# One program block for three stages, prefetched output weights, a scan, and the own value tiles as TensorE's first work

**Profiler page.** The page is one execution under the profiler, slowest core; times in us unless marked ns, Lnnn a source line. Parts: engine busy times, 40 slices in busy tenths (PEclk is TensorE's granted clock), DMA queues, the critical chain, the costliest instruction groups (busy, mean ns, idle before and its releaser), DMA issues. The chain is left out here.

```text
span 532.0 us, 8944 instructions; the slowest of 8 cores (524.5 to 532.0 us)
## 1 busy us (share of the span) xinstructions
PE 498.2 (94%) x3809; PEld 437.7 (82%) x3809; DVE 254.5 (48%) x454; ACT 151.8 (29%) x257; POOL 21.1 (4%) x28
## 2 busy tenths in 40 slices
PE   2999999999999979989999799998789999999998
PEld 1788988888886958868889689784689999999997
DVE  3878654446236779515454452393113117635300
ACT  4742230051122881124234222433003112431100
POOL 0000000000000000020000410210000000000000
PEclk9999999999999979999999999899989999999999
DMA  7940080004003622048425999763488999865981
GB/s 209 334 128 0 15 299 24 1 1 159 0 1 114 206 86 73 22 145 257 170 78 158 299 323 285 244 239 120 100 269 310 289 290 304 277 248 195 307 301 57
DMA packets 19454, 92.28 MB, mean 173 GB/s; under 512 B 4008, under 2 KB 5680, under 8 KB 10968
## 3 DMA queue, kind: packets, MB, share of 16 engines
q1 hardware_dynamic: 17064, 74.81, 42.8%
q0 software_dynamic: 2352, 16.91, 10.1%
HBM read 90.07 MB, written 1.64 MB: 172 GB/s over the span
## 5 line engine op out<-in xcount | busy, mean ns | idle before, releaser
L211 PE MATMUL psum<-h,weights 128*128 128x132 f32 x768 | 87.7, 276 | 0.7 <-DVE normed L1787 0.7
L211 PEld LDWEIGHTS psum<-h,weights 128*128 128x128 f32 x768 | 86.9, 190 | 0.8 <-DVE normed L1787 0.8
L362 PE MATMUL psum<-w_high,h_high 128*128 128x512 f32 x168 | 68.3, 406 | 11.5 <-DVE w_low_v L711 11.5
L211 PE MATMUL psum<-h_own,weights 128*128 128x132 f32 x640 | 76.5, 278 | 1.9 <-ACT fv_t L550 0.6
L211 PEld LDWEIGHTS psum<-h_own,weights 128*128 128x128 f32 x640 | 73.5, 190 | 3.9 <-issue 0.9
L364 PE MATMUL psum<-w_high,h_low 128*128 128x512 f32 x168 | 67.1, 400 | 0.0
L362 PEld LDWEIGHTS psum<-w_high,h_high 128*128 128x128 f32 x168 | 32.1, 191 | 19.1 <-issue 10.4
L363 PE MATMUL psum<-w_low,h_high 128*128 128x512 f32 x112 | 43.9, 392 | 0.0
L364 PEld LDWEIGHTS psum<-w_high,h_low 128*128 128x128 f32 x168 | 31.9, 190 | 7.7
L1787 DVE TENSOR_TENSOR normed<-psum,rs 128x132 f32<-128x132 f32 x48 | 14.2, 296 | 44.3 <-PE psum L211 42.5
L211 PE MATMUL psum<-m,weights 128*128 128x132 f32 x256 | 29.0, 276 | 0.0
(11 more groups left out here) (331 smaller groups left out, 693.6 us busy)
## 6 DMA issues: line engine op xcount, KB each, us to landing
weights<-group SPq DMA_DIRECT2D x50, 1024.0 KB, 5.5
weights<-group SPq DMA_DIRECT2D x8, 768.0 KB, 11.3
x_again<-x_before SPq DMA_DIRECT2D x7, 512.0 KB, 7.7
scratch<-x_before_t SPq DMA_DIRECT2D x6, 512.0 KB, 9.9
weights<-group SPq DMA_DIRECT2D x4, 512.0 KB, 9.4
k_dec<-x_own_t SPq DMA_DIRECT2D x1, 528.0 KB, 11.8
x_own<-x_own_t SPq DMA_DIRECT2D x1, 528.0 KB, 4.0
scratch<-x_before_t SPq DMA_DIRECT2D x2, 256.0 KB, 5.5
```

The lines of the kernel that those rows point to most:

```text
L211: mm = pe.matmul(out[:, 0:NO], w[:, k, P * i:P * i + P], rhs[:, k, :], start=(k == 0), stop=(k == rows - 1))
L362: pe.matmul(banks.one(use), h_high[:, k, tokens], w_high[:, k, :], start=(k == 0), stop=False)
```

**Timings so far.**

| | before |
|---|---|
| time, median of 3 runs | 534.31 us (533.43 to 567.1) |
| the profiled execution's own time | 534.47 us |
| its span on the slowest core | 532.0 us |
| TensorE busy | 498.2 us, 94% |
| VectorE / ScalarE / GpSimd busy | 254.5 / 151.8 / 21.1 us |
| bytes moved | 92.28 MB, mean 173 GB/s |
| granted clock of TensorE, mean | 0.981 (slowest core) |
| TensorE busy in 0 to 10 us | 0.00 us |
| TensorE busy in 190 to 200 us, clock | 6.39 us, 0.66 |
| TensorE busy in 375 to 390 us, clock | 11.02 us, 0.89 |
| data rate in 390 to 420 us | 287 GB/s |

**Reference program.**

```python
# layer 0: forgetting attention and retention, one output projection
h = rms_norm(x, g_norm)
fq, fk, fv, ff, fg, rq, rk, rv, rg = split(h @ w_in)      # 1024 -> 5128 columns
fq, fk = rms_norm(fq, g_q), rms_norm(fk, g_k)             # by head of 64
logf = log_sigmoid(ff + b_f); c = cumsum(logf)
a = softmax(fq @ fk.T * 64**-0.5 + c_q - c_k, causal) @ fv * silu(fg)
r = layer_norm(retention(rope(rq), rope(rk), rv)) * silu(rg)
x = x + concat(a, r) @ w_out                              # 1536 -> 1024
# layer 1: gMLP with a causal 128x128 mix over the tokens of a chunk
u, v, gate = split(rms_norm(x) @ w_in_odd)                # 1024 -> 3 * 2048
v = layer_norm(gelu(v))
x = x + (gelu(u) * mix(v) * silu(gate)) @ w_out_odd       # 2048 -> 1024
```

**Patch.** One block holds all three stages, and each engine runs its three parts without a meeting. The own value tiles (`fv`) become TensorE's first products: they take own tokens times the gain, without the norm, while the weights land in four parts, and VectorE multiplies the norm in when it takes them. The own tokens are loaded ahead of the first chunk's. Exp and Ln of the forget gate move behind the squares of query and key. The suffix sum of ten doubling adds is one scan. The scores of the first two heads come before the last retention sum, and the select products use 64 rows for each head of a pair. Three of the eight output weight blocks have places of their own outside the ring, and are loaded once the retention rows are normalised; own tokens for the residual are loaded in the second stage; the squares of layer 1's norm are added on VectorE ahead of one matmul. Lines that are only indented otherwise are left out.

```diff
+APART = (G_EO + 4, G_EO + 5, G_EO + 6)
+SLOTS_OF = [... if g < G_EO else (SLOTS + APART.index(g),) if g in APART
+            else ((g - G_EO + 2 - sum(f < g for f in APART)) % SLOTS,) for g in range(len(GROUPS))]
...
+        def scores(pe, c):
+            for h in heads:
+                pe.matmul(banks.one(("s", h), 2 * BANK)[:, SEQ - P:SEQ], ident[:], causal[:], start=True, ...)
...
+                    pe.matmul(banks.one(("s", h), 2 * BANK)[:, cols], fq_own[rows, c, :], k_t[rows, c, cols], ...)
...
+                    mm = pe.matmul(banks.one(("s", h), 2 * BANK)[:, cols], sel[rows, h, :], bias[rows, cols],
+                                   start=False, stop=True, skip_group_check=True)
...
-        project(nc, a, S, tensors, e)
+        first = project(nc, a, S, tensors, e)
         e.m_t = sb("m_t", [P, KM, NO])
-        attend(nc, a, S, tensors, e)
-        finish(nc, a, S, tensors, e)
+        second = attend(nc, a, S, tensors, e)
+        third = finish(nc, a, S, tensors, e)
+        with nc.Block() as block:
+            @block.tensor
+            def _(pe):
+                first[0](pe)
+                second[0](pe)
+                third[0](pe)
...
 # project, tensor
+            for i in range(HP):
+                banks.open(pe, ("fv", (G_FV, i)), 4 + i)
+            for k in range(KD):
+                if k % 2 == 0:
+                    pe.wait_ge(e.first_landed[k // 2], 16)
+                if k % (KD // 2) == 0:
+                    pe.wait_ge(own_scaled, 1 + k // (KD // 2))
+                for i in range(HP):
+                    mm = pe.matmul(banks.one(("fv", (G_FV, i)), NO), e.weights(G_FV)[:, k, P * i:P * i + P], h_own[:, k, :],
+                                   start=(k == 0), stop=(k == KD - 1))
...
-                pe.wait_ge(own_ready, KD)
-                e.own_tile(pe, G_FV, "fv", 0, h_own)
...
+                if k == KD - 2:
+                    pe.wait_ge(bias_ready, 6)
+                    pe.wait_ge(fq_ready, 4)
+                    pe.wait_ge(fk_ready, 3)
+                    banks.wait_read(pe, ("k_turned", NP - 1))
+                    e.scores(pe, 0)
 # project, sync
-                load_x_half(0)
+            load_own_half(0)
                 e.load_first(sp, 0)
-                load_x_half(1)
+            load_own_half(1)
                 e.load_first(sp, 1)
                 e.load_first(sp, 2)
-                load_x(1)
+            load_x_half(0)
                 e.load_first(sp, 3)
-                sp.dma_start(x_own, a["x_own_t"]).then_inc(own_landed, 16)
+            load_x_half(1)
+            load_x(1)
 # project, scalar
-                act.wait_ge(ab_ready, 1)
-                act_steps.did(act.activation(ab, ab, ACT.Exp))
-                act_steps.wait(act)
-                act.activation(ab, ab, ACT.Ln, bias=e.one[0:H, :]).then_inc(ln_ready, 1)
...
                 act.activation(qk_sq[:, 1], fk_t[:], ACT.Square).then_inc(qk_squared, 1)
+            act.wait_ge(ab_ready, 1)
+            act_steps.did(act.activation(ab, ab, ACT.Exp))
+            act_steps.wait(act)
+            act.activation(ab, ab, ACT.Ln, bias=e.one[0:H, :]).then_inc(ln_ready, 1)
 # project, vector
+                dve.tensor_tensor(h_own[:, part, :], x_own[:, part, :],
+                                  g_own[:, part].unsqueeze(2).broadcast_to([P, KD // 2, NO]), ALU.mult).then_inc(own_scaled, 1)
...
+                        dve.tensor_tensor(fv_t[:, i, :], banks.one(use, NO), own_rs, ALU.mult).then_inc(banks.free(use), 1)
...
-                far = 1
-                while far < SEQ:
-                    dve_steps.wait(dve)
-                    dve_steps.did(dve.tensor_tensor(later_f[:, 0:SEQ - far], later_f[:, 0:SEQ - far],
-                                                    later_f[:, far:SEQ], ALU.add))
-                    far *= 2
+            later = log_f[:, SEQ - 1:0:-1]
+            dve_steps.did(dve.tensor_tensor_scan(later_f[:, SEQ - 2::-1], later, later, 0.0, ALU.add, ALU.min))
 # attend, sync
-                for g in range(G_EO, G_EO + SLOTS):
+            for g in (G_EO, G_EO + 1):
                     e.load_weights(sp, g)
+            banks.wait_written(sp, ("v_nat_new", 1))
+            sp.wait_ge(q_ready, 2)
+            e.load_own(sp)
                 sp.wait_ge(e.stored, 16 * e.n_stored[0])
+            sp.wait_ge(o_normed, 3)
+            for g in APART[:2]:
+                e.load_weights(sp, g)
+            for g in (G_EO + 2, G_EO + 3, APART[2]):
+                e.load_weights(sp, g)
 # finish, tensor
-                    if i >= 2:
-                        sum_squares(i - 2)
-                sum_squares(KD - 2)
                 e.own_tile(pe, G_V, "v1", 0, h1, 4, h1_ready)
-                sum_squares(KD - 1)
+            banks.open(pe, "x1_ss", 4)
+            pe.wait_ge(x1_summed, 1)
+            pe.matmul(banks.one("x1_ss", NO), e.ones[:], x1_sum[:], start=True, stop=True).then_inc(banks.full("x1_ss"), 1)
 # finish, sync
-                sp.dma_start(x_own[:], a["x_own_t"]).then_inc(own_landed, 16)
-                sp.dma_start(g_odd[:], a["norm_odd_t"]).then_inc(own_landed, 16)
...
-                for g in range(G_EO + SLOTS, len(GROUPS)):
+            for g in range(APART[2] + 1, len(GROUPS)):
                     e.load_weights(sp, g)
```

More of the change, by code:

```diff
@@ L154, in build @@
         eps, one = sb("eps", [P, 1]), sb("one", [P, 1])
-        w_landed = [S(f"weights{i}_landed") for i in range(SLOTS)]
+        w_landed = [S(f"weights{i}_landed") for i in range(SLOTS + len(APART))]
         first_landed = [S(f"first_weights{i}_landed") for i in range(4)]
@@ L160, in weights @@
             _, _, rows, cols = GROUPS[g]
+            if g in APART:
+                return e.apart[APART.index(g)][:].rearrange("p (k c) -> p k c", k=rows)
             at = SLOT * SLOTS_OF[g][0]
@@ L1120, in _ @@
-                for c in range(HP):
-                    mm = pe.matmul(out[0:DL, SROWS * c:SROWS * c + SROWS], k_rot[:, c, P:NO], q_pad[:, c, :, P:NO],
-                                   start=(c == 0), stop=True, skip_group_check=True)
-                mm.then_inc(banks.full("scores_new"), 1)
-                own(G_RG + 1, "rg", 0)
-                for use in ("k_nat", "k_nat_new", ("v_nat", 0), ("v_nat", 1), ("v_nat_new", 0), ("v_nat_new", 1)):
-                    banks.wait_read(pe, use)
@@ L1128, in _ @@
-                for use, k_, v_ in (("add", k_nat, v_nat), ("add_new", k_nat_new[:], v_nat_new[:])):
-                    out = e.single(pe, use)
-                    for h in range(H):
-                        c, at = h // 2, DK * (h % 2)
-                        mm = pe.matmul(out[at:at + DK, P * c:P * c + P], k_[:, c, at:at + DK], v_[:, h, :],
-                                       start=(h < 2), stop=True, skip_group_check=True)
-                    mm.then_inc(banks.full(use), 1)
-                turn_past(2)
@@ L1157, in _ @@
-                mm.then_inc(banks.full("out_new"), 1)
-                turn_past(3)
-                score_past(2)
-                def sums(name, src, ready, first=0, last=3):
-                    flat = src.rearrange("p h t -> p (h t)")
-                    pe.wait_ge(ready, 1)
-                    for i in range(first, last):
-                        use = (name, i)
-                        out = e.single(pe, use)
-                        pe.matmul(out[:, 0:third], mean_of[:], flat[:, third * i:third * i + third], start=True,
-                                  stop=True).then_inc(banks.full(use), 1)
@@ L1241, in _ @@
-                retention_part(0, 5)
-                out = e.single(pe, "o_new_t")
-                banks.wait_read(pe, "past_o")
-                pe.wait_ge(fold_ready, 1)
-                for c in range(HP):
-                    rows = slice(SROWS * c, SROWS * c + SROWS)
-                    mm = pe.matmul(out[:, rows], o_new[:, P * c:P * c + P], fold_over[:, rows], start=(c == 0), stop=True,
-                                   skip_group_check=True)
-                mm.then_inc(banks.full("o_new_t"), 1)
@@ new lines, in tensor @@
+            banks.wait_read(pe, ("rk_own", (G_RK, 3)))
+            partner("k", e.rk_t, 6)
+            turn_values("v_nat", P, slice(0, P))
+            partner("q", rq_t, 2)
+            turn_values("v_nat_new", DL, slice(P, NO))
+            out = e.single(pe, "new_sums")
+            banks.wait_read(pe, "f_new")
+            pe.matmul(out[0:DL, 0:H], neg_upto[:], f_new[:], start=True, stop=True).then_inc(banks.full("new_sums"), 1)
+            turn_past(0)
+            own(G_RG, "rg", 3)
+            pe.wait_ge(k_ready, 2)
@@ new lines, in tensor @@
+            for use, rows, cols in (("k_nat", P, slice(0, P)), ("k_nat_new", DL, slice(P, NO))):
+                out = e.single(pe, use)
+                for c in range(HP):
+                    mm = pe.transpose(out[0:rows, P * c:P * c + P], k_dec[:, c, cols], e.ident[:])
+                mm.then_inc(banks.full(use), 1)
+            turn_past(1)
```

(133 more changed lines are left out.)

2363 lines of the change are left out of this document (1156 added, 1207 removed).

**After the run.** The kernel now needs 3.7% less time.

The changed kernel took 514.62 us (median of 4 runs, 513.03 to 515.67), the kernel before 533.87 us on the same chip: a ratio of 0.963, 95% interval 0.960 to 0.967, so 19.3 us or 3.7% faster. In some executions the cores of one half of the chip, or of both, are granted a lower clock and the time is longer; the ratios leave these out, the medians count them. The span of the slowest core fell from 532.0 to 513.7 us.

What follows compares the result with a forecast made beforehand. TensorE was taken to bound the kernel, busy 498.2 of 532.0 us. Gains of 3 + 5 + 1.4 + 9.2 + 2.5 = 21 us, less 3 us for new waits, gave 18 us: about 516 us, range 510 to 524.

Steps and rivals of the forecast that it cites:

- the allowance: Output layer: 3 us taken off the summed gains for waits on weights that appear once TensorE comes sooner.
- The second border and the output weights: Waits for own tokens (3.68 us) and output weights (2.15 us), with slow instructions behind each, go: 9.2 us together.
- one sum product in place of eight: One sum matmul replacing eight on TensorE saves 1.5 us.
- The squares ahead of Exp and Ln: Squares of query and key first, ahead of two table loads: TensorE's 3.61 us wait and slow running go, 5 us.
- The first border: TensorE's wait at the first border goes, 1.43 us, entered in the sum as 1.4.
- The select products with half the rows: Halved select products on TensorE save about 1 us.
- the start: Own value tiles start near 8.5 us while weights land, taking 7.6 us out of a busy stretch: 3 us gained.
- The way to slower: Output blocks wait for normalised retention rows; 5.4 MB of loads take 19 us, ending near 538 us; slower 0.03.

**Why the prediction was right, and which step of it missed.**

The forecast was 516 us from a sum of 21 us of gains less 3 us for new waits; measured were 514.62 us, 19.3 us below the kernel before. Direction and size were right, and all gains but the first were forecast at the right places. One step had the wrong sign, the allowance was put in the wrong place, and that the number came out within 2 us is in part luck: the first error is 5 us in the median core and 7 us in the slowest, the unneeded allowance gave 3 us back, and small terms made up the rest.

Below, times between two products of TensorE that both kernels have are compared, in the slowest core if nothing else is said. A border is the place between two of the three former program blocks, where all engines met.

**The main cause of the outcome** is that TensorE lost its waits, with the slow products behind them, around the two borders, because what it waited for now starts earlier. Before, the four waits there were 3.61, 1.43, 3.68 and 2.15 us, 10.9 us in all, and the products behind three of them took 5.8 us longer than their like; in the changed kernel 0.39 us of this is left. The output projection went from 34.2 to 23.2 us, and the work around the squares and the first border from 127.3 (84.0 and 43.3) to 119.3 us (81.1 and 38.2); everything from layer 1 on stayed at 122.3 us. With the load of own tokens for the residual put back behind the end of the attention, and with it only the loads behind it, the kernel took 521.26 us: 6.6 of the 19.3 us hang on when that one load is issued, though the median core lost only 1.0 us.

**The second border and the output weights** were forecast at 9.2 us of waits and slow products and 1.5 us for one sum product in place of eight. The output projection became 11.0 us shorter, 8.8 us in the median core. The reason was given only in part. The forecast took the wait for the fifth output weight block to go because three blocks have places outside the ring. With all blocks in the ring again the projection still took 23.2 us. That wait goes by the joining of the program blocks, without these places: the queue of loads no longer stands at a meeting and behind eight other loads, and the fifth block's load was issued at 369.5 us in place of 381.6. With three program blocks, own tokens loaded after the second and all blocks in the ring, seven of eight cores waited for that block again (0.64 to 1.71 us); with three program blocks, the places outside the ring and own tokens loaded early, none did. So such places can stand in for the joining, and beside it they bring nothing more. The sum products stand in the rows of the kernel before with 0.22 us from each to the next product (388.02 to 388.24), seven of them in this stretch: the 1.5 us are there.

**The squares ahead of Exp and Ln** were forecast at 5 us. From the transposes of the own values to the products with the squares TensorE needed 84.0 us before and 80.3 us now in the median core, 3.7 us less; putting the squares behind Exp and Ln again, on the kernel with the four PSUM banks named below, brought back 84.0 us in the four cores where it could be read. Behind the wait, those products and the next three took 4.0 to 4.9 us before and 2.5 us now, 1.5 to 2.5 us more. Together that is 5.2 to 6.2 us. On the table loads, the Trainium skill (ScalarE: Activation LUTs, What ACT_TABLE_LOAD costs) gives about 1283 ns for each; the trace agrees, with 1.28 us ahead of Exp and 1.28 us ahead of Ln.

**The first border** was forecast at 1.4 us, what TensorE showed idle at it. With three program blocks in place of one it cost near 2.5 us: 1.7 us up to the first own product of the attention, of which 1.53 are the wait itself, and 0.8 us behind it, of which 0.51 are a second wait, for ScalarE's copy of the last state rows, which the meeting holds back.

**The select products with half the rows** were forecast at about 1 us. One pair's scores took 3.49 us before (246.65 to 250.14) and 2.93 us after (242.50 to 245.43). The three pairs after the first give 1.6 us together, the first 0.5 us.

**The step that failed is the start**: "I count 3 us gained" for the own value tiles as TensorE's first work. TensorE did begin earlier, at 8.92 us in place of 10.42, and where nothing was lost in exchange the early tiles were worth 3.7 us: 508.43 us with them and four PSUM banks for the own retention key tiles, against 512.15 us with the value tiles in their old place. But in their old place they did a second job. They were 7.5 us of work for TensorE while ScalarE was still held by VectorE's norm of the last chunk. With them gone, TensorE came to the second own retention key tile at 62.7 us, whose bank ScalarE freed only at 66.8 us: 4.13 us of idling, and then 48 instructions in 8.45 us in place of 5.65. The work up to the transposes of the own values came out 2.0 us longer in the median core, not 3 us shorter, and 4.0 us longer in the slowest. With four banks for the retention key tiles in place of two in turn, and nothing else changed, the kernel took 508.43 us, 6.2 us less (5.2 us by the ratios, as the two were not measured together), and this stretch 6.9 us less. The forecast asked what the tiles would fill, and not what they had been filling.

**The allowance of 3 us** was for waits on weights in the output projection. None came there: 0.39 us for own tokens is the only wait in it, and layer 1 runs 122.3 us in both kernels. The sum came out near because the new loss of 6.9 us stood elsewhere, and smaller terms were larger than counted: 1 us more for the scores, and 1.7 us in the part of the attention with the sample tokens, which is only 0.1 us in the median core.

**One gain stands in no step.** The products of the retention sum over earlier tokens, 147 of them behind the squares, follow one another at 0.232 us in all cores of the kernel before and at 0.227 us in every later kernel, also with three program blocks, with the value tiles in their old place, or with the squares last; that is 0.7 us. The value products of the first 60 us are 0.233 us apart before and 0.229 us after, 0.6 us more. None of the runs shows why.

**The way to slower** that was named, output blocks held back until the retention rows are normed, didn't come about. The two blocks outside the ring that are loaded first were issued at 349.8 us, 28 us ahead of their first use, and the ring's third and fourth at 354.4 us, 18 us ahead of theirs.

Of the 16.7 us that the four waits cost before, 5.8 were not waiting but slow products. The granted clock was 0.50, the lower of the two levels (1.2 against 2.4 GHz), from 194 to 198 us in the kernel before and from 66 to 72 us in the changed one, each time around an idle time of TensorE, of 3.6 and 4.1 us, and sets of products there took 1.5 to 2 times as long. So TensorE's busy time makes 8.5 of the 18.3 us by which the slowest core's span fell, though its products are nearly the same.

The 5.1 us gained between the products with the squares and the first own product of the attention are, by the rows of both kernels, about 2.4 us of slow products, 1.6 us at the meeting, 0.7 us of the closer retention sum and 0.5 us for the first pair of scores. What stays open is why that sum runs closer, and what the early value tiles and the four banks are worth each by itself.

**What to carry to other kernels.**

When work is moved out of a busy stretch to fill a gap, ask what waited behind it there: the engines that ran late under its cover now stand in the open, and the cheapest remedy may be one buffer more, as the four banks here. A stage's end costs mostly by what it holds back in the queue of loads, so look at when each load is issued and not only at when it is waited for. When two parts of a change cure the same wait, as the joined blocks and the places outside the ring here, take each out alone before either is credited. A wait of some microseconds on TensorE is to be priced with the products behind it, here 1.7 to 2.8 us more.

**What the runs showed of the hardware.**

- Own tokens (528 KB), loaded at the same point of the program, were added 3.4 to 3.7 us after the issue on five cores, 4.7 and 4.9 us on two, and 6.8 us on the slowest, and the kernel paid for the slowest: 6.6 us, where the median core lost 1.0.
- Exp and Ln one behind the other each brought a table load of 1.28 us. The Trainium skill (ScalarE: Activation LUTs, Table sets: the hidden batching unit) names a set that holds both; this program loaded a table for each, and no run here tried them in one.
- After the wait of 4.13 us, 48 float32 instructions took 8.45 us; right behind other products they took 5.65 us. The wait of 0.39 us in the output projection had no such slow set behind it (48 instructions in 5.67 us). Of the waits between, that of 2.15 us in the slowest core before had one (24 instructions in 4.61 in place of 2.86 us), and one of 1.63 us in another core had none (2.94 us).
- ScalarE's rows took as long where TensorE's mean clock was 0.97 as in the kernel before: table load 1.28, Exp 1.06, Ln 1.15 us in both.
